# A mixture-of-experts step whose expert rows are gated before an accumulating, ordered scatter

**Profile.** One profiled execution on the slowest core, in us unless ns is written; L12 is line 12 of the kernel. 1 busy time (PEld: TensorE's weight loads), 2 busy tenths in 40 slices (PEclk: granted clock), 3 DMA queues, 4 the chain that ended last, 5 costly groups with the idle time before them and its releaser, 6 DMA issues.

```text
span 826.8 us, 18832 instructions
## 1 busy us (share of the span) xinstructions
PE 773.8 (94%) x7388; PEld 479.3 (58%) x7388; DVE 450.4 (54%) x1128; ACT 249.5 (30%) x595; POOL 74.5 (9%) x86
## 2 busy tenths in 40 slices
PE   4999999999999999999999999999899999888884
PEld 4666666666666666666666665455455555444441
DVE  3376687786786786886876937144113211111116
ACT  4223352441452433433524533131111111111112
POOL 3000003000000000000000000001223223222100
PEclk9999999999999999999999999999999999999998
DMA  9552168160251250431600771978999999999985
GB/s 218 134 130 66 27 181 143 29 181 10 64 154 25 50 143 25 107 86 25 173 20 25 241 262 42 372 300 333 306 388 384 387 384 384 389 377 392 391 313 193
DMA packets 117638, 162.37 MB, mean 196 GB/s; under 512 B 27973, under 2 KB 92279, under 8 KB 110920
## 3 DMA queue, kind: packets, MB, share of 16 engines
q1 hardware_dynamic: 100852, 149.14, 53.7%
q0 software_dynamic: 5968, 8.54, 4.4%
q10 hardware_dynamic: 10773, 4.06, 1.9%
HBM read 156.00 MB, written 15.73 MB: 208 GB/s over the span
## 4 chain that ended last, share of the span: by engine, by line
PE 65%; DVE 14%; SPq 8%; DMA 6%; issue 4%; ACT 1%; DVEq 1%; POOL 0%; POOLq 0%; ACTq 0%
PE bank L775 19%; PE bank L1189 9%; PE bank L952 5%; PE bank L1086 4%; PE bank L1196 4%; SPq L537 3%; DMA shared<-in_exp_up 3%; PE bank L781 3%; PE bank L1182 2%; SPq L540 2%; PE bank L747 2%; DVE vecs L1760 2%; PE bank L885 2%; PE bank L894 2%; DVE vecs L1732 2%
## 5 line engine op out<-in xcount | busy, mean ns | idle before, releaser
L775 PE MATMUL bank<-xnT,wall 128*128 128x320 f32 x656 | 198.1, 443 | 2.8 <-DVE wkv L1797 1.4
L775 PEld LDWEIGHTS bank<-xnT,wall 128*128 128x128 f32 x656 | 118.0, 189 | 51.5 <-DVE wkv L1797 4.3
L2105 DVE SCALAR_TENSOR_TENSOR vecs<-vecs,bank 128x128 f32<-128x128 f32 x32 | 9.2, 287 | 129.5 <-ACT vecs L1585 126.8
L2101 DVE COPY vecs<-bank 128x512 f32<-128x512 f32 x32 | 22.1, 691 | 58.1 <-PE bank L1196 46.2
L952 PE MATMUL bank<-xnT,wall 128*128 128x320 f32 x128 | 47.9, 456 | 0.3
L1585 ACT ACTIVATE vecs<-bank 128x128 f32<-128x128 f32 x32 | 8.9, 277 | 122.2 <-PE bank L1189 122.2
L1189 PE MATMUL bank<-vecs,scratch 128*64 128x256 f32 x352 | 40.4, 382 | 4.4 <-DMA vecs<-in_exp_up 3.6
L1344 ACT ACTIVATE shared<-bank 128x256 f32<-128x256 f32 x32 | 12.3, 385 | 105.0 <-PE bank L775 98.3
L670 POOL DMA_INDIRECT merged<-xn2d,gidx x4 | 3.7, 917 | 445.3 <-DVE gidx L2057 444.3
L1189 PE MATMUL bank<-scratch 128*64 128x256 f32 x320 | 38.4, 395 | 5.7 <-DMA scratch<-in_exp_up 4.6
L676 POOL DMA_INDIRECT ybuf<-vecs,sidx x30 | 30.7, 1024 | 70.3 <-DVE vecs L2101 67.6
(11 more groups left out here) (416 smaller groups left out, 1380.4 us busy)
## 6 DMA issues: line engine op xcount, KB each, us to landing
wall<-in_w_in SPq DMA_DIRECT2D x58, 512.0 KB, 5.6
vecs<-in_exp_gate SPq DMA_DIRECT2D x11, 1024.0 KB
vecs<-in_exp_up SPq DMA_DIRECT2D x11, 1024.0 KB
scratch<-in_exp_gate SPq DMA_DIRECT2D x10, 1024.0 KB
scratch<-in_exp_up SPq DMA_DIRECT2D x10, 1024.0 KB
scratch<-in_exp_down SPq DMA_DIRECT2D x6, 1024.0 KB
shared<-in_exp_gate SPq DMA_DIRECT2D x10, 512.0 KB
shared<-in_exp_up SPq DMA_DIRECT2D x10, 512.0 KB
```

What stands on the lines that cost most here:

```text
L775: q = mm(tpbank(L, name), wbuf[name][:, k, :], xnT[:, k, :], start=(k == 0), stop=(k == KC - 1))
L2101: CP(ye[:, e % 2, :], bank[6 + e % 2][:]).then_inc(S("ye"), 1)
```

**Starting point.**

- median of 3 runs: 830.42 us (829.09 to 832.72)
- the profiled execution: 828.65 us, its span 826.8 us
- granted TensorE clock, mean: 0.992
- busy: TensorE matmul / weight load: 773.8 us (94%) / 479.3 us (58%)
- busy: VectorE / ScalarE / GpSimd: 450.4 us (54%) / 249.5 us (30%) / 74.5 us (9%)
- DMA, busy tenths in the last 14 of 40 slices: 78999999999985
- DMA moved: 162.37 MB, mean 196 GB/s
- queue of GpSimd's DMA (software): 5968 packets, 8.54 MB, 4.4% of the 16 engines' span
- VectorE, L2105, 128x128 elements: 287 ns each
- VectorE copy of the down bank, L2101, 128x512 elements: 32 of 691 ns each
- GpSimd scatter L676: 30 of 1024 ns each

**Reference program.**

```python
def _hier_moe(x, rg, rgb, re, reb, wg, wu, wd):
    B, T, D = x.shape                      # D = 1024
    t = x.reshape(B * T, D)                # 256 prompt rows, 64 sample rows
    pg = jax.nn.softmax((t @ rg + rgb).astype(jnp.float32), axis=-1)
    p_top, g_idx = lax.top_k(pg, 1)
    le = (t @ re + reb).astype(jnp.float32).reshape(-1, N_GROUPS, EXPERTS_PER_GROUP)
    le_g = jnp.take_along_axis(le, g_idx[:, :, None], axis=1)[:, 0]
    q, e_idx = lax.top_k(jax.nn.softmax(le_g, axis=-1), TOP_K_INNER)      # 2 experts
    q = q / jnp.sum(q, axis=-1, keepdims=True)
    w_grp = jnp.sum(jax.nn.one_hot(e_idx, EXPERTS_PER_GROUP) * q[..., None], axis=1)
    comb = (jax.nn.one_hot(g_idx[:, 0], N_GROUPS)[:, :, None] * w_grp[:, None, :] * p_top[:, :, None]).reshape(-1, N_EXPERTS)
    h = jax.nn.silu(jnp.einsum('nd,edf->nef', t, wg)) * jnp.einsum('nd,edf->nef', t, wu)
    h = h * comb[:, :, None]
    y = jnp.einsum('nef,efd->nd', h, wd)
    return y.reshape(B, T, D)
...
    x = x + _hier_moe(_rmsnorm(x, norm2), ...)
y = _rmsnorm(x, final_norm)
```

**Change tried.** Gates are computed before the index products; a second set of small products brings each slot's gate to its partition (`gcol`). The copy out of the bank becomes a multiplication by `gcol`. The scatter adds to a single buffer of token rows, zeroed early, and waits until the scatter before it has landed. At the end one buffer is read and added, the gated diagonal products for the sample rows go, and the one-hot matrices of the last two experts carry no gates, since their rows are gated already.

```diff
--- before.py
+++ after.py
@@ -380,15 +380,14 @@
         xgT = scratch2[:, 2048:3072].rearrange("p (b k s) -> p b k s", b=2, k=KC)
         ye = vecs[:, 8192:9216].rearrange("p (b d) -> p b d", b=2)
         th, hh, hT = (vecs[:, 9216 + 128 * j:9344 + 128 * j] for j in range(3))
-        ya = [wall[:, 0:3 * D].rearrange("p (t d) -> p t d", t=3), scratch[:, 0:3 * D].rearrange("p (t d) -> p t d", t=3)]
+        ya = wall[:, 0:3 * D].rearrange("p (t d) -> p t d", t=3)
         fnb = scratch3[:, 0:D]
         late = consts[:, CONST["blk"][0]:CONST["m1"][1]]
         slotT = [late[:, 256 * t:256 * t + 256].rearrange("p (e c) -> p e c", e=ON_CHIP) for t in range(2)]
         slotT.append(late[:, 512:640].rearrange("p (e c) -> p e c", e=ON_CHIP))
         dup = late[:, 640:1408].rearrange("p (t e c) -> p t e c", t=3, e=ON_CHIP)
-        gate2 = [vrows, vT]
         fb = [bank[j] for j in (0, 1, 2, 5, 4)]
-        sl2, ge, ge2 = (sb(n, [P, 3 * ON_CHIP]).rearrange("p (t e) -> p t e", t=3) for n in ("sl2", "ge", "ge2"))
+        sl2 = sb("sl2", [P, 3 * ON_CHIP]).rearrange("p (t e) -> p t e", t=3)
         rw = sb("rw", [P, KC, NG + NE])
         rb = sb("rb", [P, NG + NE])
         lg = sb("lg", [P, 3, NG + NE])
@@ -407,11 +406,13 @@
         over = mflat[:, 1024:1024 + 6 * (NE + NOV + 1)].rearrange("p (q e) -> p q e", q=6)
         which = mflat[:, 1280:1280 + 6 * (NE + NOV)].rearrange("p (q e) -> p q e", q=6)
         cell = mflat[:, 1536:1536 + 6 * CAP].rearrange("p (q s) -> p q s", q=6)
-        rowf, tokf = sb("rowf", [P, NE + NOV]), sb("tokf", [CAP, NE + NOV])
+        rowf, tokf = sb("rowf", [P, NE + NOV]), sb("tokf", [P, NE + NOV])
         gidx, sidx = sb("gidx", [CAP, NE + NOV], U32), sb("sidx", [P, NE + NOV], U32)
         gidxo, sidxo = sb("gidxo", [CAP, 1], U32), sb("sidxo", [P, 1], U32)
         xn2d = nc.dram_tensor("xn2d", (N, D), F32, kind="Internal").ap()
-        ybuf = nc.dram_tensor("ybuf", (2 * QROWS, D), F32, kind="Internal").ap()
+        ybuf = nc.dram_tensor("ybuf", (N, D), F32, kind="Internal").ap()
+        gated = mflat[:, 1024:1024 + 6 * (NE + NOV)].rearrange("p (q e) -> p q e", q=6)
+        gq, gcol = sb("gq", [P, 6]), sb("gcol", [P, NE + NOV])
         yhalf = ybuf.rearrange("r (h f) -> (r h) f", h=2)
         assert at[0] <= 6848 and taken_to[0] <= 2080 and taken_to[1] <= 2144, (at, taken_to)
 
@@ -629,12 +630,10 @@
             sp.wait_ge(S("gu"), max(LAST_OF[2], LAST_OF[4]) + 1)
             for j in range(2):
                 sp.wait_ge(S(f"y_out{j}"), 8 * (NE - ON_CHIP))
-            for q in range(2):
-                for t in range(2):
-                    sp.dma_start(ya[q][:, t, :], ybuf[QROWS * q + t * P:QROWS * q + t * P + P, :]).then_inc(S(f"ya{q}{t}"), 16)
-                for h in range(2):
-                    src = ybuf[QROWS * q + NPROMPT:QROWS * q + N, 512 * h:512 * h + 512]
-                    sp.dma_start(ya[q][at64(h), 2, 0:512], src).then_inc(S(f"ya{q}2"), 16)
+            for t in range(2):
+                sp.dma_start(ya[:, t, :], ybuf[t * P:t * P + P, :]).then_inc(S(f"ya{t}"), 16)
+            for h in range(2):
+                sp.dma_start(ya[at64(h), 2, 0:512], ybuf[NPROMPT:N, 512 * h:512 * h + 512]).then_inc(S("ya2"), 16)
             for t in range(2):
                 sp.wait_ge(S("y_fin"), t + 1)
                 sp.dma_start(o["y_p"][0, t * P:t * P + P, :], x1[:, t, :]).then_inc(S("stored"), 16)
@@ -657,11 +656,10 @@
             nc.gpsimd.memset(Yd, 0.0).then_inc(S("blank"), 1)
             pool.wait_ge(S("first_in"), 16)
             pool.wait_ge(S("merged"), 1)
-            for q in range(2):
-                for j in range(N // 64):
-                    pool.dma_start(ybuf[QROWS * q + 64 * j:QROWS * q + 64 * j + 64, :].rearrange("r (n c) -> r n c", c=64),
-                                   ident[0:64, None, 64:128].broadcast_to([64, D // 64, 64])).then_inc(S("pool_dma"), 16)
-            pool.wait_ge(S("pool_dma"), 16 * 6 + 32 * (N // 64))
+            for j in range(N // 64):
+                pool.dma_start(ybuf[64 * j:64 * j + 64, :].rearrange("r (n c) -> r n c", c=64),
+                               ident[0:64, None, 64:128].broadcast_to([64, D // 64, 64])).then_inc(S("pool_dma"), 16)
+            pool.wait_ge(S("pool_dma"), 16 * 6 + 16 * (N // 64))
             pool.wait_ge(S("idx"), 1)
             pool.wait_ge(S("xn2d"), 64)
 
@@ -674,7 +672,7 @@
 
             def scatter(b, e):
                 pool.indirect_dma_start(yhalf, bass.IndirectOffsetOnAxis(ap=e, axis=0), ye[:, b, :], None,
-                                        bounds_check=4 * QROWS - 1, oob_is_err=False).then_inc(S(f"y_out{b}"), 16)
+                                        bounds_check=2 * N - 1, oob_is_err=False, compute_op=ALU.add).then_inc(S(f"y_out{b}"), 16)
 
             for e in range(NE - ON_CHIP + 6):
                 if ONE_HOT <= e < NE:
@@ -684,6 +682,8 @@
                 if e >= 6:
                     if e == 6:
                         pool.wait_ge(S("idx"), 2)
+                    if e > 6:
+                        pool.wait_ge(S(f"y_out{(e - 7) % 2}"), 16 * ((e - 7) // 2 + 1))
                     pool.wait_ge(S("ye"), e - 5)
                     scatter(e % 2, sidx[:, e - 6:e - 5])
             pool.wait_ge(S("ov"), 1)
@@ -1172,7 +1172,12 @@
                 for c in range(6):
                     n = TILES[c % 3][1]
                     for x in range(2):
-                        q = mm(bank[1][at64(x), 0:NE + NOV], cell[0:n, c, :], which[0:n, c, :], start=(c == 0), stop=(c == 5),
+                        mm(bank[1][at64(x), 0:NE + NOV], cell[0:n, c, :], which[0:n, c, :], start=(c == 0), stop=(c == 5),
+                           skip_group_check=True)
+                for c in range(6):
+                    n = TILES[c % 3][1]
+                    for x in range(2):
+                        q = mm(bank[1][at64(x), 64:64 + NE + NOV], cell[0:n, c, :], gated[0:n, c, :], start=False, stop=(c == 5),
                                skip_group_check=True)
                 q.then_inc(S("idx_ps"), 1)
 
@@ -1251,8 +1256,8 @@
                 for t in range(3):
                     for d in range(2):
                         b = fb[2 * t + d][:] if t < 2 else fb[4][at64(d), :]
-                        q = mm(b, slotT[t][at64(d), x, :], ye[at64(d), x, :], start=(x == 0), stop=(x == 1 and t < 2), skip_group_check=True)
-                    if x == 1 and t < 2:
+                        q = mm(b, slotT[t][at64(d), x, :], ye[at64(d), x, :], start=(x == 0), stop=(x == 1), skip_group_check=True)
+                    if x == 1:
                         q.then_inc(S("fin_ps"), 1)
 
             up(0)
@@ -1296,10 +1301,6 @@
                     pe.wait_ge(S("hT"), j + (NE + 1))
                     mm(bank[6][:, 0:128], ident, ident, start=True, stop=True)
                     DN(bank[6], 0).then_inc(S("dn"), 1)
-            for q in range(2):
-                pe.wait_ge(S(f"ya{q}2"), 32)
-                last = mm(fb[4][:], gate2[q][:], ya[q][:, 2, 0:512], start=False, stop=(q == 1), skip_group_check=True)
-            last.then_inc(S("fin_ps"), 1)
             both_halves(9)
 
 
@@ -2039,6 +2040,13 @@
             go(TT(which, over[:, :, 0:NE + NOV], over[:, :, 1:NE + NOV + 1], SUB))
             step(RED(dv6[:, :, None], over[:, :, 1:NE + NOV + 1], AX.X, ADD))
             step(STT(dv6[:], dv6[:], -float(CAP), sl6[:], MUL, ADD))
+            dve.wait_ge(S("gexp"), 2)
+            step(RED(col(3), dg[:], AX.X, ADD))
+            step(TS(col(4), col(7), 1.0, None, ADD))
+            step(TT(col(4), col(4), col(3), MUL))
+            step(nc.vector.reciprocal(gq[:, 0:3, None], col(4)))
+            step(TT(gq[:, 3:6, None], gq[:, 0:3, None], col(7), MUL))
+            step(TT(gated, which, gq[:, :, None].broadcast_to([P, 6, NE + NOV]), MUL))
             dve.wait_ge(S("rt_in"), 16 * 5)
             step(TT(which, which, ids[:, :, None].broadcast_to([P, 6, NE + NOV]), MUL))
             TT(cell, dv6[:, :, None].broadcast_to([P, 6, CAP]), C("j64")[:, None, :].broadcast_to([P, 6, CAP]), EQ).then_inc(S("hot"), 1)
@@ -2050,37 +2058,20 @@
             CP(ovi[:, 0:NOV + 1], ovf[:, 0:NOV + 1]).then_inc(S("ov"), 1)
 
             dve.wait_ge(S("idx_ps"), 1)
+            go(CP(gcol[:], bank[1][:, 64:64 + NE + NOV]))
             step(TS(rowf[:], bank[1][:, 0:NE + NOV], float(EMPTY), None, ADD))
-            step(TS(tokf[:], rowf[0:CAP, :], QROWS - 0.5, -float(QROWS), GE, MUL))
-            step(TT(tokf[:], tokf[:], rowf[0:CAP, :], ADD))
-            step(TS(tokf[:, ONE_HOT:ONE_HOT + 4], tokf[:, ONE_HOT:ONE_HOT + 4], N - 1.0, None, MIN))
-            CP(gidx[:], tokf[:]).then_inc(S("idx"), 1)
-
-            def gates():
-
-                step(TS(rowf[:], rowf[:], 2.0, C("half01"), MUL, ADD))
-                CP(sidx[:], rowf[:]).then_inc(S("idx"), 1)
-                dve.wait_ge(S("gexp"), 2)
-                step(RED(col(3), dg[:], AX.X, ADD))
-                step(TS(col(4), col(7), 1.0, None, ADD))
```

(44 more changed lines are left out.)

**Estimate beforehand.** Scatters, each waiting for the landing before it, were taken to bound the kernel. 20 + 2 + 2 + 1 - 3.5 = +21.5 us, or 852 us, shaded to 848 us, 8 in 10 between 826 and 875 us.

**Outcome.** The edit cost 3.2% of the run time.

| | before | after |
|---|---|---|
| median | 830.36 us (4 runs) | 858.85 us (858.01 to 859.51, 4 runs) |
| ratio | | 1.0322, 95% interval 1.0285 to 1.0359 |
| span of the profiled execution | 826.8 us | 857.4 us |
| GpSimd busy | 74.5 us (9%) | 87.2 us (10%) |

What follows compares the result with a forecast made beforehand.

Steps and rivals of the forecast that it cites:

- Main cause: In the experts, each scatter starts only when the one before has landed; forecast as the likeliest cost, +20 us.
- The size of a link: Between ordered adding scatters: 7.5 to 8.5 us, 8 in the middle, against 7.32 us before; 29 x (8 - 7.32) = +20 us.
- What softened it: In the experts, slower experts leave the DMA engines freer and scatters land sooner; sum shaded from 852 to 848 us.
- A plain scatter would just fit: In the experts, a scatter without addition, ordered, would fit into the 7.32 us that each had before.
- The added reads against the weights: While weights stream in, the adding scatters' reads of old rows compete with them: +0 to 4 us, say 1.
- The steps in front: Ahead of the indices, about eight VectorE steps and twelve matmuls more delay the first gathers: +2 us.
- the end: After the scatters, one buffer is read back in place of two, so the final additions start earlier: -3.5 us.
- the last landing: At the last scatter, the addition makes the landing 2 us later: +2 us.
- The other side: In the experts, addition costs landings nothing, scatters stay under 7.3 us, only the shorter end remains: 826 us; faster by over 0.5%, 0.12.

**Why the forecast of a slower kernel was right, and where its sum was off.**

The forecast was 848 us, 8 in 10 between 826 and 875 us; measured were 858.85 us.

**Main cause, right.** The forecast said that the order turns the scatters into a chain, each starting after the landing of the one before, and that this chain, and not TensorE or the weights, sets the time. It does, from 589 to 804 us: in the changed kernel 25 of 30 scatters waited for the landing before them, 145.4 us together, and landings make 23% of the chain of waits. With a second buffer, so that the same adding scatters wait for the one two before them, the kernel took 840.66 us, 18.2 us less. With neither order nor addition, but all the rest of the change, it took 826.31 us, so the two cost 32.5 us (that kernel reads back only the first choices' rows and leaves the second choices out of the output). And both are needed for that: the order alone added to the kernel before cost 6.2 us (837.55 us), the addition alone 7.7 us (839.04 us). A plain scatter lands in 7.0 us beside the weights, an adding one in 8.7 us; with about 0.75 us from landing to next start that is a link of 7.7 or 9.4 us, where the kernel before spent 7.32 us for each expert. While the weights load, the addition makes 0.4 us of excess into 2.1 us. Over all 29 links the mean is 7.66 us with the order alone and 8.51 us with both, so the last scatter starts 11.0 and 36.0 us later than before. TensorE's granted clock was lower in the changed kernel (0.91 of the 2.4 GHz level from 650 to 770 us, where TensorE was busy 98 of the 120 us; 1.00 and 0.96 in the two halves of that stretch before), but it is no rival: from 589 to 804 us the chain holds only landings and what GpSimd spends up to its next start.

**Why a landing is that late.** The weights keep the DMA engines full. In the changed kernel the same scatters land in 3.8 us in the median after 800 us, when the weights are in. With half of the bytes of the later experts' weights left out (so that the output is wrong), an adding scatter landed in 6.2 us and a plain one in 4.1 us, and order and addition together cost 1.7 us in place of 32.5. The Trainium skill, in "DMA: Bandwidth & Descriptors", section "Queues, rings and completion order", says that a DMA engine goes round the queues it has work for and drains a whole packet of one before it turns to the next. By that rule the packets of a scatter would wait for packets of weights, and landings would shorten as the weights thin out; the 8.7, 6.2 and 3.8 us agree with that. No run here separates it from slower memory under load.

**The size of a link, too small.** The forecast took 8 us from start to next start, from 7.0 us of a gather and 6.08 us of the last scatter, and added 20 us. It left out the 0.75 us from a landing to the next start, though the trace of before shows the same delay between the copy's end at 799.13 and the scatter at 799.90 us. It also took the last scatter's 6.08 us, at a time when few weights were left, as a sign of the plain landing; the gather's 7.0 us was the right one of the two. The links took 9.4 us, and 23 of them put the 24th scatter at 804.67 us, where before it started at 750.8 us: +54 us. From the chain of the kernel before (start us, us, what):

```profile
598.57 3.60 PE bank L1189 x32
...
605.33 3.60 PE bank L1189 x32
...
798.43 0.70 DVE vecs L2101
...
799.19 0.71 issue
```

**What softened it, foreseen too small.** The forecast took 4 us off, since slower experts would leave the DMA engines freer. In the middle they did not: the engines stayed nine tenths busy or more, and landings stayed near 8.7 us. But the chain does not hold to the end. The weights are in only about 5 us later than before (from 800 to 805 us the DMA engines are busy 0.49 of the time before and 0.94 in the changed kernel, from 805 to 810 us there 0.61), and now ahead of TensorE, so the last six links go at the pace of TensorE and of 3.8 us landings: 5.2 us from scatter to scatter, where before they took (799.9 - 750.8) / 6 = 8.2 us and waited for weights. That gives 18 us back. Two errors of opposite sign partly cancelled: 29 links of 9.4 us would have cost 60 us; +20 us were forecast for the links, +34.6 us measured. That the total stayed inside the range owes something to this luck.

**"A plain scatter would just fit", wrong.** It was said that a plain ordered scatter fits into 7.32 us. With the order alone the kernel took 837.55 us against 831.32 us: its link is 7.7 us. The 7.32 us is also a mean of two stages: TensorE's 6.76 us for an expert at first (598.57 to 605.33 us in the rows above), 8.2 us beside the weights in the last six.

**The added reads against the weights.** Forecast at 1 us, within 0 to 4. Alone, the addition cost 7.7 us: GpSimd's queue took 10.6% in place of 7.5% of the engines' time from 590 to 800 us, and the last load of weights in the chain landed 7.4 us later. In the changed kernel itself TensorE waited for no weights there, so this cost was hidden behind the slower chain.

**The steps in front, and the end.** Forecast +2 us in front and the last landing 2 us later; the first gather started 2.35 us later (577.96 against 575.61 us) and the first scatter 1.4 us later, and the last landing took 2.4 us less, since the weights were in. In the kernel with neither order nor addition the delay in front vanished behind the weights. The end was forecast 3.5 us shorter; from the last landing to the end the changed kernel took 17.8 in place of 20.8 us, 3.0 us less.

**The other side.** If a landing had been no obstacle, the kernel should have taken 826 us. The kernel with neither order nor addition took 826.31 us, so that is what the gated copy and the single read-back are worth by themselves. The match is closer than the sum behind it: 830.42 - 3.5 is 826.9 us, and the steps in front, for which it took nothing, vanished behind the weights.

**What to carry to other kernels.**

Before ordering transfers one behind another, compare a whole link (start to landing under the load of that stage, and the delay to the next start) with the time that each now has; here 7.7 us against 7.32 us cost 6 us, and 9.4 us cost over 30. A landing read at the quiet end of a kernel says little of the busy middle (6.08 us there, 7.0 us here), and a plain transfer's says little of an adding one's (8.7 us). Where accumulation needs an order, a second buffer that lets a transfer wait for the one two before it took away 18.2 us for one more read-back.

**What the runs showed of the hardware.**

- An adding indirect scatter kept GpSimd for 1.56 us in place of 1.01 us, and with the same rows it raised the packets of GpSimd's queue, from 590 to 800 us, from 4459 to 6176 and its share of the engines' time from 7.5% to 10.6%, while the recorded bytes stayed at 4.7 to 4.8 MB.
- Beside a saturated weight stream it landed in 8.7 us from its start, a plain one in 7.0 us; after the weights, the adding one landed in 3.8 us in the median, and the last two plain ones of the kernel with the order alone in 2.6 and 2.3 us. With half the weights' bytes it was 6.2 and 4.1 us. Of the 1.7 us between the two beside the full stream at most 0.55 us is the longer issue; what makes the rest was not separated.
- From a landing to the start of GpSimd's next scatter passed about 0.75 us.
